# A decoder trunk on one core, with and without idle products on TensorE during its waits

## What was changed

Every call of `keep_clock` and the function itself are taken out: 12 products before the first projection, 4 in the first cross-attention's norm, 14 in each of the four norms that follow (there is no transpose for the final one), 4 after the convolution's taps, 14 before the transposes of the attention heads, and 11 and 3 in the router of each layer. All waits stay.

```diff
-            def keep_clock(n, b=4):
-
-                for _ in range(n):
-                    t.matmul(bank(b), idle[:, 0:P], idle, start=True, stop=True)
-
             def norm_T(n):
...
                 if n == N_XA0:
                     late_quarter(0)
-                    keep_clock(4)
-                elif n > N_MEM:
-                    keep_clock(14)
                 pe.wait_ge(xs_act, n + 1)
                 pe.wait_ge(xs_dve, n + 1)
...
-                keep_clock(12, 0)
                 split_unit(0, 0, T_MIX, True, True)
                 norm_T(N_MEM)
...
                 ins.then_inc(taps_done, 1)
-                keep_clock(4, 6)
                 pe.wait_ge(conv_done, HH)
...
                 unit(1, 9, memT, False, part=1)
-                keep_clock(14)
                 pe.wait_ge(do_read, DH)
                 pe.wait_ge(on_ready, 1 + TB)
...
                 ins.then_inc(rl_done, 1)
-                keep_clock(11)
                 pe.wait_ge(member_ready, L + 1)
...
                 ins.then_inc(rank_done, 1)
 
-                keep_clock(3)
                 pe.wait_ge(hi_split, TB * (L + 1))
```

## The computation

```python
def rms_norm(x, g):
    y = xf * lax.rsqrt(jnp.mean(xf * xf, axis=-1, keepdims=True) + EPS)
    return (y * g)

for i in range(DEPTH):                      # DEPTH = 2
    h = rms_norm(x, norm_mix_g[i])
    if i % 2 == 0:
        y = hgrn_conv_mixer(h, ...)         # gated recurrence (4 heads) and a causal 31-tap convolution
    else:
        y = diff_attention(h, ...)          # 8 heads, two softmax maps each
    x = x + y
    x = x + memory_cross_attention(rms_norm(x, norm_xattn_g[i]), mem_n, xa_wq[i], xa_wkv[i], xa_wo[i])
    x = x + hierarchical_moe(rms_norm(x, norm_ffn_g[i]), ...)
return rms_norm(x, final_norm_g)

def hierarchical_moe(h, w_grp, b_grp, w_exp, b_exp, w1, w3, w2):
    ...                                     # top-1 of 4 groups, then top-2 of its 4 experts
    for e in range(N_EXPERTS):              # 16 experts, hidden width 512
        hid = jax.nn.silu(t @ w1[e]) * (t @ w3[e])
        out = out + gate[:, e:e + 1] * (hid @ w2[e])
```

## The kernel as it stood

| what | value |
|---|---|
| median of 3 runs | 1065.52 us (1061.62 to 1066.34) |
| profiled execution, own time | 1062.6 us |
| its span | 1060.8 us |
| mean granted TensorE clock | 0.976 |
| TensorE busy | 981.5 us, 93% of the span |
| VectorE, ScalarE, GpSimd busy | 350.7, 343.8, 307.3 us |
| TensorE and DMA on the chain that ended last | 79% and 8% |
| idle products | 118, of 379 ns in the median |

### Its profile

One profiled execution on the slowest core, in us unless ns is written; L12 is line 12 of the kernel. 1 busy time (PEld: TensorE's weight loads), 2 busy tenths in 40 slices (PEclk: granted clock), 3 DMA queues, 4 the chain that ended last, 5 costly groups with the idle time before them and its releaser, 6 DMA issues.

```text
span 1060.8 us, 15995 instructions
## 1 busy us (share of the span) xinstructions
PE 981.5 (93%) x6360; PEld 700.8 (66%) x6360; DVE 350.7 (33%) x723; ACT 343.8 (32%) x598; POOL 307.3 (29%) x293
## 2 busy tenths in 40 slices
PE   5999998999889999978799999899898999999994
PEld 4987987798655555544399786479775555455451
DVE  3251464213453333322310043421336333233234
ACT  5655313545511111111355533444551111111012
POOL 3875642754310000000168500175340000001000
PEclk9999999999989999999899999999998999999997
DMA  9994532421739999999985532332264999999941
GB/s 347 394 274 159 190 128 79 159 107 54 281 154 425 424 422 428 423 427 422 394 292 167 179 132 91 147 133 107 79 235 182 399 424 428 426 422 425 417 159 40
DMA packets 54678, 280.47 MB, mean 264 GB/s; under 512 B 2472, under 2 KB 3504, under 8 KB 38064
## 3 DMA queue, kind: packets, MB, share of 16 engines
q1 hardware_dynamic: 53088, 276.55, 66.2%
q10 hardware_dynamic: 1488, 2.48, 0.7%
HBM read 275.62 MB, written 1.06 MB: 261 GB/s over the span
## 4 chain that ended last, share of the span: by engine, by line
PE 79%; DMA 8%; DVE 6%; ACT 4%; issue 1%; POOL 1%; DVEq 0%; ACTq 0%; SPq 0%; POOLq 0%
PE ps L1470 24%; PE ps L1770 20%; PE ps L1799 10%; DMA ring<-in_moe_w 7%; PE ps L1808 3%; PE ps L1486 3%; PE ps L1504 3%; PE ps L1491 3%; PE ps L1715 1%; PE ps L1442 1%; PE ps L1560 1%; PE ps L1699 1%; PE ps L1754 1%; PE ps L1542 1%; PE ps L1508 1%
## 5 line engine op out<-in xcount | busy, mean ns | idle before, releaser
L654 POOL TENSOR_TENSOR arena_r<-ring,arena_r 128x512 fp32r<-128x512 f32 x112 | 145.5, 1310 | 192.5 <-ACT arena_r L704 186.3
L1770 PE MATMUL ps<-ring,arena 128*64 128x256 f32 x1536 | 175.2, 381 | 5.4 <-DMA ring<-in_moe_w 5.4
L1770 PEld LDWEIGHTS ps<-ring,arena 128*64 128x64 f32 x1536 | 111.0, 137 | 69.4 <-issue 21.7
L617 POOL COPY arena<-arena 128x256 f32 x64 | 24.0, 403 | 404.8 <-PE ps L1770 327.6
L654 POOL TENSOR_TENSOR vmem_r<-ring,kmem_r 128x512 fp32r<-128x512 f32 x80 | 106.5, 1347 | 81.8 <-ACT kmem_r L704 77.5
L1799 PE MATMUL ps<-ring,xs 128*64 128x512 f32 x384 | 91.1, 617 | 7.9 <-DVE xs L1328 4.5
L1342 DVE SCALAR_TENSOR_TENSOR hT_r<-ps,st,hT_r 64x512 fp32r<-64x512 f32 x64 | 48.0, 750 | 138.3 <-ACT hT_r L919 137.3
L704 ACT ACTIVATE arena_r<-ring 128x512 fp32r<-128x512 f32 x112 | 68.8, 631 | 65.5 <-PE ps L1470 65.5
L926 ACT ACTIVATE xs<-ps 128x256 f32<-128x256 f32 x32 | 12.3, 384 | 222.4 <-PE ps L1770 222.4
L1470 PE MATMUL ps<-arena_r,hT_r 128*128 128x512 f32 x256 | 70.7, 396 | 1.8 <-issue 1.8
L704 ACT ACTIVATE kmem_r<-ring 128x512 fp32r<-128x512 f32 x80 | 49.4, 630 | 56.2 <-PE ps L1470 56.0
(11 more groups left out here) (307 smaller groups left out, 1560.5 us busy)
## 6 DMA issues: line engine op xcount, KB each, us to landing
ring<-in_moe_w SPq DMA_DIRECT2D x66, 2048.0 KB, 19.6
spare<-in_moe_w SPq DMA_DIRECT2D x10, 2048.0 KB, 17.7
arena<-in_moe_w SPq DMA_DIRECT2D x10, 2048.0 KB, 22.7
extra<-in_moe_w SPq DMA_DIRECT2D x10, 2048.0 KB, 22.5
ring<-in_xa_wkv SPq DMA_DIRECT2D x7, 2048.0 KB, 11.0
ring<-in_even_w_in SPq DMA_DIRECT2D x6, 2048.0 KB, 20.8
ring<-in_odd_w_qkv SPq DMA_DIRECT2D x6, 2048.0 KB, 22.5
ring<-in_xa_wq SPq DMA_DIRECT2D x4, 2048.0 KB, 8.9
```

What stands on the lines that cost most here:

```text
L617: g_.tensor_copy(hsel[:, k, (e % 2) * CAP:(e % 2 + 1) * CAP], hd[:, k, bass.ds(at, CAP)]).then_inc(hsel_ready, 1)
L654: g_.tensor_tensor(lo, ring[:, slot(L, u), k * 512:(k + 1) * 512], hi.bitcast(F32), ALU.subtract).then_inc(piece_lo, 1)
L1770: ins = t.matmul(bank(to)[64 * c:64 * c + 64, r * S:(r + 1) * S], tokens[:, k, :], w[:, k, c, :], start=(k == 0), stop=(k == KD - 1))
```

## Timing with the edit

Slower: a run takes 0.87% more time than it did.

The changed kernel takes 1070.50 us (median of 13 runs, 1065.27 to 1074.79), the kernel before 1061.62 us beside it (13 runs, 1055.83 to 1066.34). The ratio is 1.0087, with a 95% interval of 1.0066 to 1.0108: slower by 0.9%, about 9 us.

The account below looks back on a forecast made before the run. TensorE was taken to hold 79% of the chain. Five cold restarts at about 1.5 us, less about 1 us, plus half a microsecond per router, made 7.5 us and a forecast of 1073 us, range 1067 to 1081 us.

Parts of the forecast that it names:

- Taking the products out saves about nothing directly: In TensorE's waits for other engines: the wait outlasts the idle products, so removing them gains about nothing.
- A cold restart costs 1.4 to 1.7 us, and then the clock is back: At norm transposes or first gather products after a wait: low clock adds 1.4 to 1.7 us, then ends.
- half a microsecond: Extra time for each of the two routers' small products at the low clock level.
- five restarts turn cold, at about 1.5 us each: Two router norms, first cross-attention norm, after the convolution, the very start: newly cold, 7.5 us before the deduction.
- the 1 us taken off for the splits: Deduction of about 1 us because the first two projections concerned are partly paced by operand splits.
- The start: Restart at the very start of the kernel: newly cold, about 1.5 us.
- restarts which are cold already get little worse: Second cross-attention norm, both gathers, in good part the second mixer's norm: already cold with idle products, little worse without.
- nearly all of it reaches the end: Nearly all of the 7.5 us lengthens the kernel; a later first expert also delays slots the weight stream needs.
- The rival that several waits stay too short for the clock to fall: No slowdown: short waits keep the clock up; time stays near 1066 us; chance of within 0.5%: 0.29.

Follow-up runs that it names:

- longer fills: Kernel before with more idle products per wait, such as 19 instead of 14 ahead of the router norms: 1058.74 us against 1060.40 us, ratio 0.9978.
- the first experiments: Against the kernel before (1060.40 us): 56 products around the routers removed, 1068.52 us; only 28 ahead of the router norms kept, 1058.93 us; longer fills, 1058.74 us.

## Afterwards

### Why the prediction was right

The time of 1070.5 us lies in the range of 1067 to 1081 us, and slower by over 0.5% was the likeliest outcome. The forecast of 1073 us stood on a time before of 1065.5 us, the median of three runs; beside the changed kernel the kernel before took 1061.6 us. So the rise was forecast at 7.5 us and measured at 8.9 us (9.2 us by the ratio). The main cause is the one named, TensorE's granted clock. The single terms, though, were wrong in both directions.

The main cause, with its numbers: without idle products TensorE is idle for 4.6 us ahead of each router norm, the granted clock falls to 0.50 (1.2 GHz), and it stays there through work that follows. In the first layer, the norm's transposes and the router products behind them take 10.3 us instead of 5.5 us, in the second 7.2 us instead of 5.5 us. With 28 of the 118 products put back, only ahead of the two router norms, the kernel took 1058.9 us against 1060.4 us for the kernel before (ratio 0.9997, 0.9980 to 1.0013). With these 28 alone removed it took 1069.3 us against 1062.3 us (ratio 1.0072, 1.0044 to 1.0101). They are both enough and needed. No effect of the other 90 can be measured: by the first interval the kernel without them lies between 0.2% faster and 0.13% slower.

- "Taking the products out saves about nothing directly" held. TensorE's busy time fell by 18 us, and its idle time ahead of the norms' transposes rose from 10.7 to 23.7 us. The stretch from the last real product to the transposes of the first router norm is 4.6 us long in both kernels.
- "A cold restart costs 1.4 to 1.7 us, and then the clock is back" is the step that failed. It was priced from a norm's transposes and from the first products of the gather (the products that collect each expert's tokens), which take 3.6 us at the low level before the clock is back. At the first router it did not come back so soon: the 16 transposes and the 32 router products, 10.3 us of work, ran at the low level to their end in three of four executions of kernels without the idle products ahead of that norm, and in the fourth for the first part. The loss there was 4.8, 4.8, 4.8 and 2.1 us, in place of 1.5 us and half a microsecond. At the second it was 1.7 us in four executions and 4.8 us in a fifth.
- That five restarts turn cold, at about 1.5 us each, was wrong for two of them. After the convolution and at the first cross-attention norm, where TensorE is idle for 1.8 and 1.5 us, the granted clock stayed at 1.00 without any idle products. Neither stage lost anything in any trace (40.4 us for the convolution's stage, 2.75 to 2.79 us for the norm's transposes). These two terms, 3 us less a part of the 1 us taken off for the splits, were never paid.
- The start, also priced at 1.5 us, lost 1.1 us on average (first projection 13.8 against 12.6 us, four traces each). In the changed kernel's trace some of it is absorbed: the convolution's taps, which start at 70.23 us after the change, are then released by the DMA of their shifted copies (62.50 us, 7.59 us long) and not by TensorE.
- That restarts which are cold already get little worse held. The gathers were cold in both kernels, and the second mixer's norm and first projections together lost 0.9 us on average. The transposes of the attention heads, which the forecast did not name, and the second cross-attention's norm lost 0.4 us each.
- That nearly all of it reaches the end held for the first router: 14 products put back there alone made the kernel 0.56% faster than with none, about 6 us by the ratios.

The windows of the changed kernel over the waits after the convolution and at the first cross-attention norm (us, busy, granted clock, DMA share, GB/s):

```profile
83.90:87.10 3.20, 1.43 (x17) 1.00 0.44 95
211.00:212.80 1.80, 0.28 (x2) 1.00 1.01 428
```

So 1.5 us times five, less 1 us, plus 1 us for the routers made 7.5 us, where the measured 9 us is mostly the two router norms. That the total came so near is in part luck: two terms that were never paid stood against one that was too small, and such a sum is no proof of its terms. The rival that several waits stay too short for the clock to fall was true for two of the waits, and did not decide the outcome.

What stays open: the stages name less than the timed runs lose. Summed over two norms, routers and gathers the 28 products are worth 5.3 us on average of the traces. In the timed comparisons they are worth 7.6 us (4.7 to 10.7) when they alone are removed, and 9.5 us when they alone are kept. The second trace of the changed kernel, in which both routers lose 4.8 us, shows 9.1 us in these stages, and how often that happens stays open. On the other side, the stages in the traces give about 2.6 us for the 90 other products (start up to the taps 0.9, second mixer 0.9, heads and second cross-attention norm 0.8), but the timed kernel without them lost at most 0.13%, 1.4 us, by its interval. The expert stages alone differ by 3.4 us between single executions, so one trace per kernel does not settle it.

### What to carry to other kernels

Look for the waits in which the clock really falls and after which the work runs slow to its end; idle products pay there and hardly anywhere else (28 of 118 did all that could be measured here). Waits that stay at a granted clock of 1.00 without them need none. Price a cold restart by the doubled duration of everything until the granted clock is back in that very stretch, not by a figure from a heavier stage. And before you make cold restarts warm, look at what releases the steps: with longer fills, the first eight products of the first layer's gather took 1.5 us less at full clock, but the whole gather only 0.9 us, because a later product then waited for VectorE.

### What the runs showed of the hardware

The fall of the clock is partly chance. The same instructions from the start to the first mixer's output projection gave that projection's stage 27.03, 28.37, 28.42 and 29.39 us in four executions; two waits of 1.8 us, with 1.1 us of transposes between them, stand ahead of it. Over all eight traces the clock was low at the start of this projection in six and full in two (27.03 us both), while single waits of 1.8 and 1.5 us after the convolution and at the first cross-attention norm left it at 1.00 in the changed kernel. The chain, here of the kernel with only the 28 products, and of the changed one, shows the projection itself:

```profile
182.01 22.06 PE ps L1469 x96
```

```profile
183.16 24.69 PE ps L1462 x96
```

Windows over its first microseconds, in the same order:

```profile
182.00:188.00 6.00, 5.99 (x26) 1.00 0.00 0
```

```profile
183.20:188.00 4.80, 4.80 (x12) 0.50 0.00 0
```

The Trainium skill, page "TensorE: Matmul & The Clock Gate", section "What's actually happening", says that the gate's measuring is free-running and does not start anew with the kernel, so that the same kernel shows a different number of slow matmuls from run to run. These traces agree as to the difference between runs, 2.4 us between executions of the same instructions in one stage; no run here shows what makes it.

The kernel's own spread, 1055.8 to 1066.3 us over 13 runs before, goes with the clock too. Over the 23 executions of the kernel before that were timed beside the first experiments, the time and the mean granted clock have a correlation of -0.84; the fastest, 1055.2 us, had a clock of 0.987, the slowest, 1064.6 us, one of 0.976.

The clock also fell while TensorE was busy. In the second layer of the kernel before, the 11 idle products behind the router products were issued without a gap, and the window inside them is granted 0.50 (first the timeline, then the window):

```profile
794.28 4.11 PE L1425 MATMUL ps<-small 128*128 128x512 bf16 x11
```

```profile
795.50:797.00 1.50, 1.50 (x5) 0.50 1.04 437
```

The same 11 took 2.5 us in the first layer, where they started at full clock. So idle products do not hold the clock everywhere; ahead of the router norms 14 or 19 of them held it in each of the seven cases traced.

The granted clock cannot be trusted at the start of a trace. After the change, the window of 12 to 14 us is recorded as granted 1.00, yet the transposes in it run at half speed, and so do the first products of the projection:

```profile
12.00:14.00 2.00, 1.46 (x7) 1.00 1.05 395
```

```profile
12.54 3.67 PE L1434 MATMUL ps<-small,xs 128*128 128x128 f32 x16 [2.37 <-ACT xs L695]
19.10 1.19 PE L1462 MATMUL ps<-hT_r,arena_r 128*128 128x256 f32 x4 [2.89 <-POOL arena_r L654]
...
25.09 0.64 PE L1462 MATMUL ps<-arena_r 128*128 128x256 f32 x4
```

Sixteen transposes take 1.80 us at full clock in the same trace (the norm of the memory), and four products of a piece 0.64 us. The same page, section "Seeing it yourself", warns that recorded clock events have been seen to be unreliable on this chip and should be checked against what a cold clock costs. This case agrees, with 3.67 us under a recorded 1.00; here the durations were that check.
